# A decoder trunk's MoE stage: the last item's program written out behind the loop, its result finished by column halves

**Profiler page.** The page is one execution under the profiler, slowest core; times in us unless marked ns, Lnnn a source line. Parts: engine busy times, 40 slices in busy tenths (PEclk is TensorE's granted clock), DMA queues, the critical chain, the costliest instruction groups (busy, mean ns, idle before and its releaser), DMA issues.

```text
span 1228.5 us, 19009 instructions
## 1 busy us (share of the span) xinstructions
PE 1204.3 (98%) x6034; PEld 1014.4 (83%) x6034; DVE 996.1 (81%) x1056; ACT 845.2 (69%) x950; POOL 32.5 (3%) x64
## 2 busy tenths in 40 slices
PE   7999999999998999999999999999999999999996
PEld 7997888887997888888888888888888888888885
DVE  5776555556648588999899899899899899899988
ACT  5334444445548477887787887787787788788776
POOL 1000000000000260000000000000000000000000
PEclk9999999999999999999999999999999999999998
DMA  7662656568430499999999999999999999999980
GB/s 236 211 240 80 229 174 202 179 228 271 144 138 1 182 394 376 358 356 357 356 357 354 354 364 353 351 357 359 347 375 345 352 369 350 349 361 353 360 300 34
DMA packets 184195, 351.77 MB, mean 286 GB/s; under 512 B 11812, under 2 KB 71268, under 8 KB 184164
## 3 DMA queue, kind: packets, MB, share of 16 engines
q1 hardware_dynamic: 184048, 351.35, 80.7%
q10 hardware_dynamic: 116, 0.03, 0.0%
HBM read 350.29 MB, written 1.05 MB: 286 GB/s over the span
## 4 chain that ended last, share of the span: by engine, by line
PE 94%; DVE 3%; ACT 2%; issue 1%; DMA 0%; ACTq 0%; DVEq 0%
PE ps L1147 29%; PE ps L1149 29%; PE ps L1148 29%; PE ps L1253 1%; PE ps L1514 1%; DVE wlo L744 1%; PE ps L1540 1%; PE ps L1541 1%; ACT whi L481 1%; PE ps L1522 1%; PE ps L1259 1%; PE ps L1224 1%; PE ps L1423 0%; DMA raw<-in_a_conv_w 0%; PE ps L1479 0%
## 5 line engine op out<-in xcount | busy, mean ns | idle before, releaser
L744 DVE TENSOR_TENSOR wlo<-raw,whi 128x1024 fp32r<-128x1024 f32 x664 | 793.7, 1223 | 159.9 <-ACT whi L481 143.9
L481 ACT ACTIVATE whi<-raw 128x1024 fp32r<-128x1024 f32 x664 | 695.2, 1060 | 267.7 <-PE ps L1149 264.0
L1147 PE MATMUL ps<-whi,hT_hi 128*128 128x512 f32 x912 | 360.4, 395 | 1.1 <-DVE hT_lo L776 0.8
L1149 PE MATMUL ps<-whi,hT_lo 128*128 128x512 f32 x912 | 355.6, 390 | 0.0
L1148 PE MATMUL ps<-wlo,hT_hi 128*128 128x512 f32 x912 | 355.0, 389 | 0.0
L1149 PEld LDWEIGHTS ps<-whi,hT_lo 128*128 128x128 f32 x912 | 171.2, 188 | 36.6
L1147 PEld LDWEIGHTS ps<-whi,hT_hi 128*128 128x128 f32 x912 | 171.3, 188 | 35.8 <-issue 1.2
L1148 PEld LDWEIGHTS ps<-wlo,hT_hi 128*128 128x128 f32 x912 | 171.5, 188 | 34.2
L1147 PE MATMUL ps<-whi,actT_hi 128*128 128x512 f32 x440 | 172.4, 392 | 0.0
L1149 PE MATMUL ps<-whi,actT_lo 128*128 128x512 f32 x440 | 171.6, 390 | 0.0
L1148 PE MATMUL ps<-wlo,actT_hi 128*128 128x512 f32 x440 | 171.2, 389 | 0.0
(11 more groups left out here) (208 smaller groups left out, 868.4 us busy)
## 6 DMA issues: line engine op xcount, KB each, us to landing
raw<-in_moe_w_gu SPq DMA_DIRECT2D x358, 512.0 KB, 5.4
raw<-in_moe_w_down SPq DMA_DIRECT2D x176, 512.0 KB, 5.3
raw<-in_ffn_w_gu SPq DMA_DIRECT2D x44, 512.0 KB, 4.8
raw<-in_a_w_in SPq DMA_DIRECT2D x24, 512.0 KB, 4.5
raw<-in_ffn_w_down SPq DMA_DIRECT2D x22, 512.0 KB, 3.7
raw<-in_w_kv SPq DMA_DIRECT2D x16, 512.0 KB, 9.5
raw<-in_a_w_out SPq DMA_DIRECT2D x8, 512.0 KB, 8.9
raw<-in_b_w_q SPq DMA_DIRECT2D x8, 512.0 KB, 4.0
```

The source lines that it names most:

```text
L481: act.activation(whi[:, ring(at)], slot(s)[:, h * HALF:(h + 1) * HALF], ACT.Copy).then_inc(hi_done, 1)
L744: dve.tensor_tensor(wlo[:, ring(at)], slot(s)[:, h * HALF:(h + 1) * HALF], whi[:, ring(at)], ALU.subtract).then_inc(lo_done, 1)
L1147: pe.matmul(to, left[0], right[0], start=first, stop=False, skip_group_check=True)
L1149: return pe.matmul(to, left[1], right[0], start=False, stop=last, skip_group_check=True)
```

**Timings so far.**

- time, median of 3: 1230.31 us (1229.9 to 1230.71)
- the profiled execution's own time: 1230.19 us
- its span: 1228.5 us
- busy, share of the span: PE 98%, PEld 83%, DVE 81%, ACT 69%, POOL 3%
- mean granted TensorE clock: 0.997
- chain that ended last, by engine: PE 94%, DVE 3%, ACT 2%, issue 1%
- split of one half, 128x1024: ACT 1060 ns, DVE 1223 ns (664 of each)
- VectorE subtraction on 128x512 from PSUM (L793): 684 ns
- ScalarE copy of 128x512 from PSUM (L504): 600 ns
- the first of the two 512 KB stores of the result, issued: 1223.79 us; median from issue to landing 2.6 us

**Reference program.**

```python
def moe_swiglu(h, w_router, w_gu, w_down):
    logits = (h @ w_router).astype(jnp.float32)
    top_val, top_idx = lax.top_k(logits, TOP_K)
    top_w = jax.nn.softmax(top_val, axis=-1)
    gates = jnp.sum(jax.nn.one_hot(top_idx, N_EXPERTS, dtype=jnp.float32) * top_w[..., None], axis=1)
    y = jnp.zeros_like(h)
    for e in range(N_EXPERTS):
        y = y + gates[:, e:e + 1].astype(h.dtype) * swiglu(h, w_gu[e], w_down[e])
    return y

        ...
        x = x + y.reshape(bsz, seq, d)
    return rms_norm(x, g_final)
```

**Change tried.** The loop runs to the last item but one on ScalarE, VectorE and TensorE; the last item is the same program written out once more, without the splits of three surplus units, without the next item's one-hot, gather, transposes and splits. SyncE no longer loads the three surplus units. The last down unit's products run column half by column half, so that each 512-column half of the result is copied, split, scattered and added on its own. Squares and their sums are taken per half (the first half's sum goes in as the bias of the square root), the scaling and the stores are per half, and the last of four stores is issued by ScalarE. The scatter writes four banks.

```diff
@@ SyncE
-            item(moe_gu[0, 0], moe_down[0, 0], items, order=ITEM_ORDER[:3])
             sp.dma_start(xq[:, 0, :], g_final.rearrange("(a n) -> a n", a=1).to_broadcast([P, D])).then_inc(gf_in, 16)
-            for t in range(TT):
-                sp.wait_ge(out_done, t + 1)
-                sp.dma_start(out[0, t * P:(t + 1) * P, :], x[:, t]).then_inc(out_s, 16)
-            sp.wait_ge(out_s, 16 * TT)
+            for n, (t, c) in enumerate(((0, 0), (0, 1), (1, 0))):
+                sp.wait_ge(out_done, n + 1)
+                cols = slice(512 * c, 512 * c + 512)
+                sp.dma_start(out[0, t * P:(t + 1) * P, cols], x[:, t, cols]).then_inc(out_s, 16)
+            sp.wait_ge(out_s, 16 * 2 * TT)
@@ ScalarE
-            with act.Fori(0, items) as i:
+            def item_program(i, final):
                 for n in range(3, ITEM_UNITS + 3):
                     kind, j, part = ITEM_ORDER[n - 3]
-                    split(U_MOE + n, i, ITEM_UNITS, 3, (0,))
-                    if n == ITEM_UNITS + 2:
+                    if not final or n < ITEM_UNITS:
+                        split(U_MOE + n, i, ITEM_UNITS, 3, (0,))
+                    if n == ITEM_UNITS + 2 and not final:
...
-                    if n - 3 == GATHER_AFTER + 1:
+                    if n - 3 == GATHER_AFTER + 1 and not final:
                         gathered(i + 1)
-                    if kind == "single" and part == 1:
+                    if kind == "single" and part == 1 and not final:
                         item_high(i + 1)
+            with act.Fori(0, final_item) as i:
+                item_program(i, False)
+            item_program(final_item, True)
+            for c in range(2):
+                cols = slice(512 * c, 512 * c + 512)
+                act.wait_ge(yc_done, c + 1)
+                act.activation(y_hi[:, cols], ps[:, c, :], ACT.Copy).then_inc(yfh_done, 1)
             act.preload_act_table(ACT.Sqrt)
             for t in range(TT):
-                act.wait_ge(comb_done, items * TT + (t + 1))
-                square(4, t, hTf[:, :, :])
-                act.activation(std[:, 4, t:t + 1], ssq[:, 4, t:t + 1], ACT.Sqrt, bias=eps_col,
+                for c in range(2):
+                    act.wait_ge(cf_done, 2 * t + c + 1)
+                    act.activation(hTf[:, c, :], x[:, t, 512 * c:512 * c + 512], ACT.Square,
+                                   accum_out=ssq_c[:, c, t:t + 1])
+                    act.drain()
+                    if c == 0:
+                        act.activation(bias_c[:, t:t + 1], ssq_c[:, 0, t:t + 1], ACT.Identity, bias=eps_col,
+                                       scale=1.0 / D)
+                act.drain()
+                act.activation(std[:, 4, t:t + 1], ssq_c[:, 1, t:t + 1], ACT.Sqrt, bias=bias_c[:, t:t + 1],
                                scale=1.0 / D).then_inc(std_done, 1)
+            act.wait_ge(out_done, 4)
+            act.dma_start(out[0, P:2 * P, 512:D], x[:, 1, 512:D]).then_inc(out_s, 16)
@@ VectorE (the loop is parted in the same way)
-            for t in range(TT):
-                combine(items, t, 2 - 2 * t)
-
+            dve.tensor_copy(gate_now, item_gate[:, :, bass.ds(final_item + 1, 1)].rearrange("p t o -> p (t o)"))
+            for c in range(2):
+                cols = slice(512 * c, 512 * c + 512)
+                dve.wait_ge(yfh_done, c + 1)
+                dve.tensor_tensor(y_lo[:, cols], ps[:, c, :], y_hi[:, cols], ALU.subtract).then_inc(yfl_done, 1)
             dve.wait_ge(gf_in, 16)
+            for n, (t, c) in enumerate(((0, 0), (0, 1), (1, 0), (1, 1))):
+                cols = slice(512 * c, 512 * c + 512)
+                dve.wait_ge(scf_done, 2 * c + t + 1)
+                dve.scalar_tensor_tensor(x[:, t, cols], ps[:, 2 + 2 * t + c, :], gate_now[:, t:t + 1], x[:, t, cols],
+                                         ALU.mult, ALU.add).then_inc(cf_done, 1)
+
             for t in range(TT):
...
-                dve.scalar_tensor_tensor(x[:, t], x[:, t], rstd[:, 4, t:t + 1], xq[:, 0], ALU.mult,
-                                         ALU.mult).then_inc(out_done, 1)
+                for c in range(2):
+                    cols = slice(512 * c, 512 * c + 512)
+                    dve.scalar_tensor_tensor(x[:, t, cols], x[:, t, cols], rstd[:, 4, t:t + 1], xq[:, 0, cols],
+                                             ALU.mult, ALU.mult).then_inc(out_done, 1)
@@ TensorE
-                        if at == GATHER_AFTER:
+                        if at == GATHER_AFTER and not final:
                             pe.wait_ge(onehT_done, i + 2)
                             gather(i + 1)
...
-                    if j == GATHER_T_TILE:
+                    if j == GATHER_T_TILE and not final:
                         gather_transposes(i + 1)
...
-                expert_down(STEPS - 1, i)
-            for t in range(TT):
-                scatter(items, t, 2 - 2 * t)
+                if not final:
+                    expert_down(STEPS - 1, i)
+                    return
+                u = U_MOE + ITEM_ORDER.index(("down", STEPS - 1, 0))
+                pe.wait_ge(al_done, i * TILES + (ACT_FFN + TILES))
+                starts = [half(2 * u + h, i, ITEM_UNITS) for h in range(2)]
+                for c in range(2):
+                    for h in range(2):
+                        last = product(ps[:, c, :], (actT_hi[:, 0, P * h:P * (h + 1)], actT_lo[:, 0, P * h:P * (h + 1)]),
+                                       weights(starts[h] + 512 * c, 512), False, h == 1)
+                    last.then_inc(yc_done, 1)
+            with pe.Fori(0, final_item) as i:
+                item_program(i, False)
+            item_program(final_item, True)
+            pe.wait_ge(onehT_done, final_item + 2)
+            for c in range(2):
+                cols = slice(512 * c, 512 * c + 512)
+                pe.wait_ge(yfh_done, c + 1)
+                for t in range(TT):
+                    pe.matmul(ps[:, 2 + 2 * t + c, :], onehotT[:, t, :], y_hi[:, cols], start=True, stop=False,
+                              skip_group_check=True)
+                pe.wait_ge(yfl_done, c + 1)
+                for t in range(TT):
+                    pe.matmul(ps[:, 2 + 2 * t + c, :], onehotT[:, t, :], y_lo[:, cols], start=False, stop=True,
+                              skip_group_check=True).then_inc(scf_done, 1)
```

More of the change, by code:

```diff
@@ L189, in trunk @@
         table = cut(4)
+        ssq_c, bias_c = cut(4, 2, 2), cut(2)
         score, expo = cut(16, 2, 8), cut(16, 2, 8)
@@ L192, in trunk @@
         iota_i = sb("iota_i", [P, P], I32)
-        table_i = sb("table_i", [P, 4], I32)
+        table_i = sb("table_i", [P, 8], I32)
         rw = sb("rw", [P, KT, NE])
@@ L278, in trunk @@
         out_done = sem("out_done")
+        yc_done, yfh_done, yfl_done, scf_done, cf_done = (
+            sem("yc_done"), sem("yfh_done"), sem("yfl_done"), sem("scf_done"), sem("cf_done"))
         def slot(s):
@@ L701, in _ @@
             act.wait_ge(tbl_done, 1)
-            items = act.value_load(table_i[0:1, 0:1], min_val=NE, max_val=MAX_ITEMS)
-            with act.Fori(0, items) as i:
+            final_item = act.value_load(table_i[0:1, 4:5], min_val=NE - 1, max_val=MAX_ITEMS - 1)
+            def item_program(i, final):
                 for n in range(3, ITEM_UNITS + 3):
                     kind, j, part = ITEM_ORDER[n - 3]
-                    split(U_MOE + n, i, ITEM_UNITS, 3, (0,))
-                    if n == ITEM_UNITS + 2:
+                    if not final or n < ITEM_UNITS:
+                        split(U_MOE + n, i, ITEM_UNITS, 3, (0,))
+                    if n == ITEM_UNITS + 2 and not final:
                         act.wait_ge(half_used, i * (2 * ITEM_UNITS) + 2 * (U_MOE + ITEM_UNITS))
@@ L715, in _ @@
                         act_high(ACT_FFN + PAIRS, 6, 0, i, TILES)
-                    split(U_MOE + n, i, ITEM_UNITS, 3, (1,))
+                    if not final or n < ITEM_UNITS:
+                        split(U_MOE + n, i, ITEM_UNITS, 3, (1,))
                     done = tile_after(n - 3)
@@ L1086, in _ @@
             dve.drain()
-            dve.tensor_scalar(table_i[:, 0:1], table[:, 0:1], float(NE), None, ALU.add).then_inc(tbl_done, 1)
+            dve.tensor_scalar(table_i[:, 0:1], table[:, 0:1], float(NE), None, ALU.add)
+            dve.tensor_scalar(table_i[:, 4:5], table[:, 0:1], float(NE - 1), None, ALU.add).then_inc(tbl_done, 1)
             split(U_MOE + 2, halves=(0,))
@@ L1104, in _, with item_program @@
             dve.wait_ge(tbl_done, 1)
-            items = dve.value_load(table_i[0:1, 0:1], min_val=NE, max_val=MAX_ITEMS)
-            with dve.Fori(0, items) as i:
+            final_item = dve.value_load(table_i[0:1, 4:5], min_val=NE - 1, max_val=MAX_ITEMS - 1)
+            def item_program(i, final):
                 for n in range(3, ITEM_UNITS + 3):
                     kind, j, part = ITEM_ORDER[n - 3]
-                    split(U_MOE + n, i, ITEM_UNITS, (0,))
```

(24 more changed lines are left out.)

**Effect.** Run time stayed within half a per cent, down by 0.45%.

The kernel after takes 1224.73 us (median of five, 1223.65 to 1225.23) against 1230.31 us before: 5.6 us less, ratio 0.9955, 95% interval 0.9944 to 0.9967. The forecast was 1226.0 us, with a range from 1224.4 to 1228.4.

What follows compares the result with a forecast made beforehand. It took TensorE to bound the last pass and a serial chain the end: 1230.3 - 2.6 (gather, transposes) - 1.9 (end) = 1225.8 us, put at 1226.0 for hand-overs, range 1224.4 to 1228.4.

Steps and rivals of the forecast that it cites:

- the next item's gather and transposes: TensorE, last pass: removing eight gather matmuls (1.8 us) and eight transposes (0.8 us) saves 2.6 us together.
- the surplus loads and splits: DMA queues, ScalarE and VectorE in the last pass: removing this work gives nothing by itself.
- the 13.3 us behind the last product: Serial chain from the last product to the span's end: by halves it loses about 2 us, at most.
- The low part of the result: Behind the last product: the second half's low part is ready at 1.4 us instead of 2.5.
- the last add: Behind the last product: the four adds by halves end at 4.3 us instead of 7.1.
- ScalarE's row of four squares, two bias terms and two roots: ScalarE, from the first add's end at 2.1 us behind the last product: binds there, about 4.7 us.
- the second root: ScalarE, behind the last product: reached at 6.9 us instead of 8.7.
- The last store: Final store to the span's end: half as large, perhaps 0.4 us shorter.
- the end of the scaling: After the second root: the scaling takes 1.5 us both before and after the change.
- hand-overs: Between halves in the end: allowance that moved the forecast from 1225.8 to 1226.0 us.
- a stop of TensorE for its instructions at the loop's end: Rival, TensorE at the loop's end with DMA queues full of weights: 5 us, giving 1231 us; slower had chance 0.05.

**Why the prediction was right in direction and too small by 1.3 us.**

The change gave 5.6 us, 1230.3 to 1224.7 us; the forecast was 1226.0, with 4.5 us as the sum of its terms. The cause has two halves. TensorE is busy all through the last pass and no longer gathers and transposes tokens for an item that doesn't come: 2.7 us when only that is taken out. And the end, from the last product (the last matmul of the last down unit) to the last store's landing, runs by column halves, so that the engines work at the same time: 2.8 us when only that and the surplus work are changed.

**Right: TensorE binds in the last pass, and the next item's gather and transposes leave its path whole.** The forecast priced eight gather matmuls at 1.8 us and eight transposes at 0.8 us from their spacing on TensorE (about 0.22 us, not the 0.39 us that a pipelined matmul lasts). With only that work removed, the kernel took 1227.4 us, 2.7 less (ratio 0.9978, 0.9969 to 0.9987), and the last product came 2.66 us earlier. This is one half of the measured outcome.

**Right: the surplus loads and splits give nothing by themselves.** With only these removed (and the last item written out behind the loop) the kernel took 1229.8 us, ratio 0.9999 (0.9990 to 1.0008), and the last product came at the same time within 0.02 us. The six splits' 6 to 7 us on ScalarE and on VectorE became idle time, VectorE's wait ahead of the last result's subtraction growing to 5.4 us. The subtraction itself started 0.13 us earlier. TensorE waited for neither engine.

**Right in kind, too small: the end.** The forecast had the 13.3 us behind the last product become about 11.4, with a loss of about 2 us as the most there could be; it became 10.3. With only the end (and no surplus work) changed, the kernel took 1227.3 us, ratio 0.9977 (0.9968 to 0.9986). This is the other half. Term by term, behind the last product:

- The low part of the result (2.5 us before) was forecast at 1.4 us and came at 1.36, the last add (7.1 before) was forecast at 4.3 and came at 4.0. The adds follow each other on VectorE without a gap, 2.74 us for four, since each needs only its own bank and half. Before, the second add waited for the scatter's last matmul.
- ScalarE's row of four squares, two bias terms and two roots was sized at 4.7 us and took 4.1 (1215.25 to 1219.34). This is the term of the forecast that was most off. The durations add up to 4.4 us, so 0.3 us of the forecast had no instruction behind them; the other 0.3 us are overlap: a read-out starts 0.54 us after the start of its 0.63 us square, and the next square at 1216.24 starts 0.09 us before the 0.29 us bias term from 1216.04 ends. The Trainium skill ("ScalarE: Activation LUTs", What ACT_TABLE_LOAD costs) says that back-to-back activations overlap by about 93 ns; the trace agrees, with 0.09 us. With the row 0.6 us shorter, its start at 2.05 us, and a forecast that had 2.1 and 4.7 make 6.9, the second root came at 6.1 us and not at 6.9.
- The last store was sized at 0.4 us less and is 0.6 us less: with whole-tile stores put back, the span ended 3.1 us behind the last scaling and with a half store 2.5.
- From the second root to the end of the scaling it takes 1.65 us and not the 1.5 forecast; that went the other way, by 0.15 us.
- From itemised gains of 2.2 us the forecast then entered 1.9 and took off another 0.2 for hand-overs. No such cost showed: where the next engine stands ready, it starts 0.03 to 0.05 us after the other ends, and 0.1 us for the first square.

**What the forecast did not price: the clock.** Before, TensorE stood still for 2.5 us ahead of the scatter; during the third matmul the granted clock fell from 1.00 to 0.50, the lower of its two levels (1.2 GHz, against 2.4), and the spacing went from 0.23 to 0.43 us. After, the scatter's high products follow the last product without a pause and the clock stays at 1.00. The Trainium skill ("TensorE: Matmul & The Clock Gate", Wait — 56ns, not 53.3ns?) gives 426.7 ns from start to start for 512 columns at the lower level, which the trace has (0.43). Matmuls of no use in the pause of the kernel before kept the clock at 1.00 and brought the eight from 3.3 to 2.1 us, but the end only from 13.3 to 12.7, because VectorE's two whole-tile adds then bound. So the clock is a part of the gain: 0.6 of the 3.0 us taken alone. The other 2.4 us lie between those 12.7 us and the 10.3 us of the kernel after, both with the clock at 1.00. What the end by halves would take with the clock at its lower level was not run.

**Not a pure gain: the squares.** In the change ScalarE squares by halves. With whole-tile squares put back, and all else kept, the span ended 9.95 us behind the last product instead of 10.3: each half carries its own read-out and a bias term besides, and the four squares in a row end later than two whole ones that start 0.7 us later. The time (1224.4 us) is too close to tell, so this rests on one trace of each.

**The rival that did not come:** a stop of TensorE for its instructions at the loop's end, 5 us, was held to be the strongest way to a slower kernel. The trace after has no wait of TensorE anywhere from 440 to 1215 us, TensorE is busy for all of the 90.20 us ahead of the last product's end, and the last item written out without the surplus work alone moved the last product by 0.02 us.

**What to carry to other kernels.**

In a software-pipelined loop, price what the last pass does for a successor that doesn't come by the engine that binds there, and by the spacing of its instructions: here TensorE's 2.6 us counted in full, and the 6 us on two other engines and 3 MB of transfers counted nothing. In a serial end, halving each step pays where two engines then work at the same time (copy, subtraction, scatter, add: 2.3 us between two traces with the clock at 1.00, 6.3 against 4.0 us behind the last product), and costs where one engine runs all the halves and each has a fixed part of its own (squares: 0.4 us). Removing one engine's slow stretch gives only what the next engine in line leaves: 1.2 us of TensorE became 0.6 us in the trace, and nothing that the time could tell.

**What was not expected of the hardware.**

The same eight scatter matmuls behind a pause of 2.4 to 2.5 us met a different clock in each of three kernels with the end by whole tiles. The stretch of the eight in the kernel before, with the gather alone removed, and with the surplus work alone removed (TensorE's busy us come first behind the length, the granted clock third from the end):

```profile
1217.70:1221.10 3.40, 3.29 (x8) 2.09 (x8) 2.51 (x4) 1.25 (x2) 0.00 (x0) 0.60 0.00 0
```

```profile
1214.90:1218.40 3.50, 3.48 (x8) 2.24 (x8) 2.46 (x3) 1.31 (x2) 0.00 (x0) 0.56 0.00 0
```

```profile
1217.60:1220.40 2.80, 2.76 (x8) 1.71 (x8) 1.31 (x2) 0.24 (x1) 0.00 (x0) 0.72 0.00 0
```

In the last of them the spacing stayed at 0.23 us for three matmuls longer. The second add starts 5.8, 5.9 and 5.2 us behind the last product, and the last two of these kernels have the same pause, 2.37 us, so the clock moves the end by up to 0.7 us. That is as much as the smaller effects looked for here, and why it fell sooner or later stays open. The traces with whole squares and with whole stores have the same scatter durations as the kernel after, so those two comparisons are free of it.

A store of 256 KB landed 2.0 us after its issue and one of 512 KB 2.6 us. The Trainium skill ("DMA: Bandwidth & Descriptors", Anatomy of one DMA — SWDGE (gpsimd) path) has a transfer as a fixed part of about 2.0 us and bytes at 436 GB/s, for the GpSimd path. The 0.6 us for 256 KB more agree with that rate. These stores were issued by SyncE and ScalarE, and the fixed part that the two rows leave with it, an estimate, is 1.4 us; for them the measurement decides.
